# Products and sums of layer 0 kept in PSUM banks instead of SBUF tiles

### Which function is being tuned?

```python
h  = rms_norm(x, g_mix); z = h @ w_in          # GLU, retention, MLA and three gates
y_a, y_b, y_c = conv_branch(...), retention(...) @ w_ret_out, attention(...) @ w_mla_out
x = x + (g_a * y_a + g_b * y_b + g_c * y_c) @ w_out
hf = rms_norm(x, g_ffn)
x = x + (silu(hf @ w_gate) * (hf @ w_up)) @ w_down      # D_FF = 2816
pg = sigmoid(rms_norm(x, g_ple) @ w_ple_gate)
x = x + pg * (p_l @ w_ple_proj)
```

### Which lines change?

Four groups of values that VectorE wrote to SBUF tiles between two of its operations now stay in the PSUM bank that the chunk came in, or in banks 4 to 7, which were idle:

- gated sums (`gated_sum`): the product overwrites its bank; for mla_out the full sum stays there too, ScalarE reads `s_hi` from it, and VectorE's subtraction for `s_lo` moves between the chunks for the first four (`mix_split`).
- updates of x (`new_x`, in place of `add_to_x` and `split_x` after w_out, ffn_out and ple_proj): x is summed into `xT`, copied into the bank, and `h_lo` is taken from the bank chunk by chunk; only then is the bank counted free. The first stage of layer 1 takes its `h_lo` from there too.
- ffn_in: the sigmoid goes to bank 4 or 5, the "up" chunk is scaled in its own bank, and the product goes to bank 6 or 7, from where `a_hi` and `a_lo` are taken.
- The waits of TensorE and ScalarE go by the new counts.

```diff
@@ -657,10 +656,10 @@
                 h = (h_hi, h_lo)
                 s_ = (s_hi, s_lo)
 
-                def h_there(w):
-                    return lambda k: pe.wait_ge(h_low.s, h_low.at(l, w * KT + k + 1))
-
-                chunks("glu", range(2), h, h_there(0))
+                def freed(stage):
+                    return lambda k: pe.wait_ge(chunk_free.s, C[stage] + k + 1)
+
+                chunks("glu", range(2), h, lambda k: pe.wait_ge(h_low.s, h_low.at(l, k + 1)))
                 token_sums(l, 0)
                 chunks("glu", range(2, 8), h)
                 chunks("qk", range(8), h)
@@ -872,15 +871,15 @@
                 pe.wait_ge(mla_split.s, mla_split.at(l, 1))
                 for m in range(KT):
                     stream_chunk("mla_out", m, 4, (s_hi[:, 4:8, :], s_lo[:, 4:8, :]))
-                chunks("w_out", range(8), s_, lambda k: pe.wait_ge(mix_low.s, mix_low.at(l, k + 1)))
-
-                chunks("ffn_in", range(2), h, h_there(1))
+                chunks("w_out", range(8), s_, freed("mla_out"))
+
+                chunks("ffn_in", range(2), h, freed("w_out"))
                 token_sums(l, 1)
                 chunks("ffn_in", range(2, 2 * FT), h)
                 for m in range(KT):
                     stream_chunk("ffn_out", m, FT, (a_hi, a_lo), (lambda k: pe.wait_ge(ffn_low.s, ffn_low.at(l, k + 1))) if m == 0 else None)
 
-                chunks("ple_gate", range(2), h, h_there(2))
+                chunks("ple_gate", range(2), h, freed("ffn_out"))
                 token_sums(l, 2)
                 chunks("ple_gate", range(2, 8), h)
                 pe.wait_ge(p_low.s, p_low.at(l, 1))
@@ -1056,7 +1055,7 @@
                         chunk(C[stage] + m, [(B[stage] + m, k * P) for k in range(KT)], h, wait_k=wait_k if m == 0 else None)
 
 
-                wide_chunks("k", range(2), lambda k: pe.wait_ge(h_low.s, h_low.at(l, k + 1)))
+                wide_chunks("k", range(2), lambda k: pe.wait_ge(chunk_free.s, C0[l - 1]["ple_proj"] + k + 1))
                 token_sums(l, 0)
                 wide_chunks("k", range(2, 4))
                 pe.wait_ge(prepared.s, 2)
@@ -1358,6 +1357,8 @@
                 def split_x(w, gain, there):
                     for k in range(KT):
                         there(k)
+                        if w:
+                            act.wait_ge(x_kept.s, x_kept.at(l, (w - 1) * KT + k + 1))
                         copy(h_hi[:, k, :], xT[:, k, :], scale=col(l, gain, k)).then_inc(h_high.s, 1)
                         A((et if k < 4 else zt)[:, k % 4, :], xT[:, k, :], ACT.Square).then_inc(x_sq.s, 1)
                     act.wait_ge(x_sum.s, x_sum.at(l, w + 1))
@@ -1368,14 +1369,13 @@
                     cut_to(B[stage] + m + 1 + AHEAD)
                     act.wait_ge(chunk_free.s, C[stage] + m + 1)
                     out = gate[:, m, :] if stage in GATES else et[:, m % 4, :]
+                    if stage == "ffn_in":
+                        out = bank[4 + m // 2 % 2][:, 0:T]
                     sigmoid(out, et[:, m % 4, :], zt[:, m % 4, :]).then_inc(exp_ready.s, 1)
 
                 def in_there(k):
                     if k < AHEAD:
                         cut_to(B["glu"] + k + 1)
-                    if l:
-
-                        act.wait_ge(x_there.s, x_there.at(l - 1, k + 1 if k < 4 else KT))
 
                 split_x(0, "g_mix", in_there)
                 for c in range(CT):
@@ -1559,29 +1559,27 @@
                 for k in range(KT):
                     cut_to(B["mla_out"] + k // 2 + 1 + AHEAD)
                     act.wait_ge(mix_done.s, mix_done.at(l, k + 1 if k < 4 else KT))
-                    copy(s_hi[:, k, :], mix[:, k, :]).then_inc(mix_high.s, 1)
+                    copy(s_hi[:, k, :], bank[(C["mla_out"] + k) % 4][:, 0:T]).then_inc(mix_high.s, 1)
 
                 def out_there(k):
                     cut_to(B["w_out"] + k + 1 + AHEAD)
-                    act.wait_ge(chunk_free.s, C["w_out"] + k + 1)
 
                 split_x(1, "g_ffn", out_there)
                 for f in range(FT):
                     exps("ffn_in", 2 * f)
                     cut_to(B["ffn_in"] + 2 * f + 2 + AHEAD)
-                    act.wait_ge(ffn_a.s, ffn_a.at(l, f + 1))
-                    copy(a_hi[:, f, :], zt[:, 2 * f % 4, :]).then_inc(ffn_high.s, 1)
+                    act.wait_ge(chunk_free.s, C["ffn_in"] + 2 * f + 2)
+                    copy(a_hi[:, f, :], bank[6 + f % 2][:, 0:T]).then_inc(ffn_high.s, 1)
 
                 def down_there(m):
                     cut_to(B["ffn_out"] + -(-(m + 1) * FT // 8) + AHEAD)
-                    act.wait_ge(chunk_free.s, C["ffn_out"] + m + 1)
 
                 split_x(2, "g_ple", down_there)
                 act.wait_ge(p_loaded.s, p_loaded.at(l, DMA))
                 copy(p_hi[:, :, :], p_raw[:, :, :]).then_inc(p_high.s, 1)
                 for m in range(KT):
                     exps("ple_gate", m)
-                cut_to(B["ple_proj"] + 2 + AHEAD)
+                cut_to(B["ple_proj"] + 1 + AHEAD)
 
 
             def sample_query(l):
@@ -1675,7 +1673,7 @@
                 for k in range(KT):
                     if k < AHEAD:
                         cut_to(B["k"] + k + 1)
-                    act.wait_ge(x_there.s, x_there.at(l - 1, k + 1 if k < 4 else KT))
+                    act.wait_ge(x_kept.s, x_kept.at(l - 1, 2 * KT + k + 1))
                     copy(h_hi[:, k, :], xT[:, k, :], scale=col(l, "g_mix", k)).then_inc(h_high.s, 1)
                     A((et if k < 4 else zt)[:, k % 4, :], xT[:, k, :], ACT.Square).then_inc(x_sq.s, 1)
                 act.wait_ge(x_sum.s, x_sum.at(l, 1))
@@ -1895,13 +1893,29 @@
                 B, C = B0[l], C0[l]
                 tap_done = {}
 
-                def split_x(w, gain):
+                def split_x(gain):
                     for k in range(KT):
-                        v.wait_ge(h_high.s, h_high.at(l, w * KT + k + 1))
+                        v.wait_ge(h_high.s, h_high.at(l, k + 1))
                         stt(h_lo[:, k, :], xT[:, k, :], col(l, gain, k), h_hi[:, k, :].bitcast(F32), ALU.mult, ALU.subtract)\
                             .then_inc(h_low.s, 1)
-                    add_squares(l, w)
-                    v.wait_ge(x_root.s, x_root.at(l, w + 1))
+                    add_squares(l, 0)
+                    v.wait_ge(x_root.s, x_root.at(l, 1))
+
+                def new_x(stage, w, gain, l_next):
+
+                    for m in range(KT):
+                        c = C[stage] + m
+                        z = bank[c % 4][:, 0:T]
+                        v.wait_ge(chunk_ready.s, c + 1)
+                        if w == 3:
+                            tt(z, z, gate[:, m, :], ALU.mult).then_inc(dve_step.s, steps.one())
+                            settled()
+                        tt(xT[:, m, :], z, xT[:, m, :], ALU.add).then_inc(x_kept.s, 1)
+                        v.wait_ge(x_kept.s, x_kept.at(l, (w - 1) * KT + m + 1))
+                        v.tensor_copy(z, xT[:, m, :]).then_inc(dve_step.s, steps.one())
+                        settled()
+                        v.wait_ge(h_high.s, h_high.at(l_next, w % 3 * KT + m + 1))
+                        stt(h_lo[:, m, :], z, col(l_next, gain, m), h_hi[:, m, :].bitcast(F32), ALU.mult, ALU.subtract).then_inc(chunk_free.s, 1)
 
                 def take(stage, m):
 
@@ -1932,7 +1946,12 @@
                         sigmoid_there(stage, m - 4)
                     take(stage, m)
 
-                def gated_sum(stage, done=None, first=False):
+                def mix_split(m):
+
+                    v.wait_ge(mix_high.s, mix_high.at(l, m + 1))
+                    tt(s_lo[:, m, :], bank[(C["mla_out"] + m) % 4][:, 0:T], s_hi[:, m, :].bitcast(F32), ALU.subtract).then_inc(chunk_free.s, 1)
+
+                def gated_sum(stage, first=False, last=False):
                     for m in range(KT):
                         c = C[stage] + m
                         v.wait_ge(chunk_ready.s, c + 1)
@@ -1941,22 +1960,21 @@
                         if first:
                             tt(mix[:, m, :], bank[c % 4][:, 0:T], gate[:, m, :], ALU.mult).then_inc(chunk_free.s, 1)
                             continue
-                        tt(zt[:, m % 4, :], bank[c % 4][:, 0:T], gate[:, m, :], ALU.mult).then_inc(chunk_free.s, 1)
-                        v.wait_ge(chunk_free.s, c + 1)
-                        ins = tt(mix[:, m, :], mix[:, m, :], zt[:, m % 4, :], ALU.add)
-                        if done is not None:
-                            ins.then_inc(done.s, 1)
-                        else:
-                            ins.then_inc(dve_step.s, steps.one())
-                    settled()
-
-                def add_to_x(stage):
-                    for m in range(KT):
-                        c = C[stage] + m
-                        v.wait_ge(chunk_ready.s, c + 1)
-                        tt(xT[:, m, :], bank[c % 4][:, 0:T], xT[:, m, :], ALU.add).then_inc(chunk_free.s, 1)
-
-                split_x(0, "g_mix")
```

(76 more changed lines are left out.)

### What did one profiled run look like?

The page is one execution under the profiler, slowest core; times in us unless marked ns, Lnnn a source line. Parts: engine busy times, 40 slices in busy tenths (PEclk is TensorE's granted clock), DMA queues, the critical chain, the costliest instruction groups (busy, mean ns, idle before and its releaser), DMA issues.

```text
span 1223.9 us, 16503 instructions; the slowest of 8 cores (1207.8 to 1223.9 us)
## 1 busy us (share of the span) xinstructions
PE 1022.2 (84%) x6269; PEld 827.3 (68%) x6269; DVE 685.8 (56%) x1040; ACT 604.0 (49%) x1120; POOL 762.7 (62%) x568
## 2 busy tenths in 40 slices
PE   3967875999967799899999997789898898779865
PEld 3967875789954598899999997674444494322232
DVE  3698698342373452567774026914674665526564
ACT  3622434356445455556556446344567446334554
POOL 3874446049820015879999966647985526857897
PEclk9987776778987799999999998887677789789988
DMA  9942330344510014575666663428784406579973
GB/s 279 275 116 89 118 107 15 91 133 159 179 52 1 1 35 130 175 228 178 186 182 182 206 199 110 136 90 253 205 244 133 143 1 207 156 233 311 315 250 131
DMA packets 55959, 190.66 MB, mean 156 GB/s; under 512 B 8390, under 2 KB 11782, under 8 KB 55240
## 3 DMA queue, kind: packets, MB, share of 16 engines
q1 hardware_dynamic: 52808, 183.00, 48.7%
q0 software_dynamic: 288, 4.72, 1.1%
q10 hardware_dynamic: 2784, 1.89, 0.5%
HBM read 186.51 MB, written 3.07 MB: 155 GB/s over the span
## 4 chain that ended last, share of the span: by engine, by line
PE 49%; DVE 12%; ACT 7%; POOL 5%; DMA 4%; issue 3%; POOLq 0%; ACTq 0%; DVEq 0%
PE bank L602 11%; PE bank L603 11%; PE bank L604 11%; POOL w_lo L590 5%; DMA w_raw<-in_stream 4%; PE bank L1025 3%; PE bank L1010 2%; ACT w_hi L1308 2%; PE bank L1011 2%; PE bank L959 1%; DVE x_sel L2377 1%; PE bank L900 1%; ACT km L1308 1%; PE bank L910 1%; DVE mix L1946 1%
## 5 line engine op out<-in xcount | busy, mean ns | idle before, releaser
L590 POOL TENSOR_TENSOR w_lo<-w_raw,w_hi 128x512 fp32r<-128x512 f32 x562 | 760.4, 1386 | 441.4 <-ACT w_hi L1308 441.0
L1308 ACT ACTIVATE w_hi<-w_raw 128x1024 fp32r<-128x1024 f32 x295 | 307.2, 1051 | 229.3 <-DMA w_raw<-in_stream 108.6
L602 PE MATMUL bank<-h_hi,w_hi 128*128 128x258 f32 x1032 | 309.8, 300 | 45.4 <-POOL w_lo L590 20.5
L603 PE MATMUL bank<-h_lo,w_hi 128*128 128x258 f32 x1032 | 303.7, 294 | 0.0
L604 PE MATMUL bank<-h_hi,w_lo 128*128 128x258 f32 x1032 | 302.9, 293 | 0.0
L602 PEld LDWEIGHTS bank<-h_hi,w_hi 128*128 128x128 f32 x1032 | 209.1, 203 | 51.5 <-issue 19.5
L603 PEld LDWEIGHTS bank<-h_lo,w_hi 128*128 128x128 f32 x1032 | 210.0, 203 | 0.2
L604 PEld LDWEIGHTS bank<-h_hi,w_lo 128*128 128x128 f32 x1032 | 209.9, 203 | 0.0
L1910 DVE TENSOR_TENSOR zt<-bank,rstd 128x258 f32<-128x258 f32 x108 | 44.9, 420 | 92.6 <-PE bank L604 90.0
L1926 DVE SCALAR_TENSOR_TENSOR yconv<-u_ext,vecs,yconv 128x256 f32<-128x256 f32 x124 | 96.3, 825 | 0.6
L1010 PE MATMUL bank<-w_hi,h_halves 128*97 128x512 f32 (+1 forms) x113 | 55.7, 493 | 17.5 <-DVE h_halves L2349 8.9
(11 more groups left out here) (441 smaller groups left out, 1874.7 us busy)
## 6 DMA issues: line engine op xcount, KB each, us to landing
w_raw<-in_stream SPq DMA_DIRECT2D x331, 512.0 KB, 4.8
tab<-in_tab SPq DMA_DIRECT2D x1, 1734.0 KB, 22.4
xT<-in_x SPq DMA_DIRECT2D x1, 1032.0 KB, 6.6
uk<-in_uk SPq DMA_DIRECT2D x2, 512.0 KB, 5.7
uv<-in_uv SPq DMA_DIRECT2D x2, 512.0 KB, 8.0
out_ret_p<-ret_stage ACTq DMA_DIRECT2D x2, 512.0 KB, 7.2
uk_t<-in_ukt SPq DMA_DIRECT2D x2, 512.0 KB, 6.8
out_ckv_o<-ckvT ACTq DMA_DIRECT2D x2, 258.0 KB, 4.4
```

Source lines behind the costliest of these rows:

```text
L590: ins = pool.tensor_tensor(w_lo[n % RAW][:, half], w_raw[n % RAW][:, half], w_hi[SPLIT_NO[n] % HIGH][:, half].bitcast(F32), ALU.subtract)
L602: a = mm(out, w[0], rhs[0], start=first, stop=False)
L603: mm(out, w[0], rhs[1], start=False, stop=False)
L1308: return A(out, in_, ACT.Copy, **kw)
```

### How long did it take before?

| what | before |
|---|---|
| time, median of 3 (lowest to highest) | 1235.85 us (1235.14 to 1238.03) |
| profiled execution: its own time, span of the slowest core | 1225.66 us, 1223.9 us |
| busy: TensorE, VectorE, ScalarE, GpSimd | 1022.2, 685.8, 604.0, 762.7 us |
| VectorE, one input in PSUM: `zt<-bank,rstd` (line 1910), mean | 420 ns |
| `xT<-bank,xT` (line 1957), mean | 427 ns |
| VectorE, both inputs in SBUF, in ffn_in: lines 2195, 2198, 2186, mean | 1165, 1402, 962 ns |
| layer 0's `mix<-mix,zt` (line 1946), mean | 939 ns |
| ScalarE, one `h_hi` (line 1308, 128x258) | 0.51 us |
| first product of ple_proj on VectorE (line 2212) starts | 745.09 us |
| a chunk of w_out, from one `xT<-bank,xT` to the next | 2.9 us |

### What was predicted before the run?

It took TensorE to bound layer 0, idle only at the seams between stages; 2.5 + 1.5 + 1 + 1.3 = 6.3 us off 1235.85 gave 1229.5 us, between 1221 and 1238 us, faster by over 0.2% with 0.67.

### What happened to the run time?

About level: a run takes 0.47% less time than it did.

| what | before | after |
|---|---|---|
| time, median (lowest to highest), runs side by side | 1237.89 us (1234.01 to 1254.65) | 1233.14 us (1228.98 to 1268.08) |
| ratio after to before, 95% interval | | 0.9953 [0.9935, 0.9971] |
| VectorE, GpSimd busy | 685.8, 762.7 us | 624.3, 748.7 us |

The account below looks back on a forecast made before the run.

Parts of the forecast that it names:

- ffn_in's own gain counts nothing: ffn_in: most of VectorE's work gets shorter, but TensorE, busy 131.00 of 131 us, hides it; counted as nothing.
- Behind mla_out 2.5 us come back: End of mla_out: four of eight s_lo subtractions done earlier, so about 2.5 of TensorE's 3.53 us idle return.
- Behind w_out 1.5 us, behind ffn_out 1 us: w_out and ffn_out: h_lo subtractions made chunk by chunk under the matmuls gain about 1.5 and 1 us.
- the 8 us addition: Layer 0's end: one addition of 8.00 us, ending with GpSimd's 13.68 us run, vanishes with its product in PSUM.
- a serial chain of 2.0 us a chunk: Layer 0's end: product, sum, copy, subtraction in series, 16 us for eight chunks; only 1 to 1.5 us gained.
- the feared way to a slower kernel: Layer 0's end: copy into PSUM waits for GpSimd, chain 3 us a chunk, costing 8 to 10 us: 1240 us; slower 0.13.
- Its 5 us for the seams: Behind mla_out, w_out and ffn_out: gains of 2.5, 1.5 and 1 us from less TensorE idle time.
- the term for layer 0's end: Layer 0's end: 1.3 us in the sum, after the serial chain takes back most of the vanished 8 us.

### Why was the prediction right?

The forecast was 1229.5 us, 6.3 us less than before. Measured was a ratio of 0.9953 [0.9935, 0.9971], 5.8 us less. The main cause of the gain is that TensorE waits less for VectorE at the three seams behind mla_out, w_out and ffn_out. With both kernels on one chip, at a granted clock of 1.00, the same matmuls there took 2.2, 2.7 and 1.8 us less in one core, 6.6 us together; in the mean of all eight cores it was 7.2 us, about half of the 13.9 us by which the time fell there.

How far this is shown: each of the other parts alone left the time where it was (the feed-forward products 1.0008 [0.9983, 1.0033], layer 0's end 1.0012 [0.9990, 1.0034], ret_out's gated sum 1.0005 with a wide interval, 0.9937 to 1.0072), and the whole change without layer 0's end kept 0.9910 [0.9895, 0.9925]. The kernel with the seams and both later gated sums alone took 1239.53 us beside 1242.87 us on its chip, without an interval. The whole change with the seams put back was not run. On the chip of the measured result the profiles can't show the cause: the profile after is 3.6 us ahead (mean of the cores) already at ret_out's first product, where nothing that the change touches has run, and four of its cores ran at a lower clock than in the profile before.

Point by point:

- *ffn_in's own gain counts nothing, TensorE hides VectorE.* Held. With the feed-forward products alone in PSUM the ratio was 1.0008, although VectorE's work in a window of 110 us fell from 77.1 to 34.4 us and a GpSimd operation from 1408 to 1291 ns, at the same clock and for as many matmuls.
- *Behind mla_out 2.5 us come back.* Nearly: 2.2 us at the full clock. The last four subtractions still stand behind the last chunk, and two of their groups wait 0.45 and 0.74 us for ScalarE's s_hi. The last addition before them also became shorter with its input in PSUM, 0.43 us instead of 1.04; how much of the gain is order and how much is PSUM was not separated here.
- *Behind w_out 1.5 us, behind ffn_out 1 us.* Right mechanism, both sized too small: 2.7 and 1.8 us at the full clock. The forecast took TensorE's idle time (1.91 and 1.48 us) as the most to be had. But while VectorE handed out h_lo piece by piece, the matmuls in between were stretched too: behind w_out 135.78 us busy before and 134.96 after, for the same 1126 matmuls. With h_lo taken from SBUF in the new order and no copy into PSUM, both stages took the same time as with it (150.13 and 28.0 us, in four cores at the lower clock), so here the order gains and not the place.
- *At layer 0's end the 8 us addition vanishes, but a serial chain of 2.0 us a chunk keeps the gain to 1.3 us.* The chain took 1.94 us a chunk, 15.57 us instead of 17.25, so 1.7 us up to the last h_lo. (The parts named in the forecast add up to 1.8 us; the rest is the wait of 0.18 us for ScalarE's h_hi and the short gaps between operations.) In a core in which the old additions take turns with GpSimd instead of one waiting for 8 us, layer 1 had its h_full tile 29.2 us after the first product, against 33.9 us with the chain, so there the change costs 4.7 us. What the part is worth in the end can't be told from zero: alone it gave 1.0012 [0.9990, 1.0034]; taken out of the whole change it moved the time from 1205.15 to 1206.87 us, with overlapping intervals. The copy from SBUF into PSUM, the feared way to a slower kernel, never waited: 0.43 us beside a GpSimd run of 22.48 us. Had the chain needed 3 us a chunk, 24 us against the 17.3 of before would have cost 6.7 us by the profile, less than the 8 to 10 that the forecast put on it.
- *What the forecast left out: the gated sum at ret_out.* It had the same pattern, an addition of two SBUF tiles beside a long GpSimd run, and the change removes it too. On one chip five of eight cores had an addition of 13.0 to 14.5 us there, and the stage cost 3.0 us in the mean over its least; in the profile that the forecast went by it was one core in eight. What it is worth in time stays open: that part alone gave 1.0005 [0.9937, 1.0072], and the whole change without it 0.9926 [0.9858, 0.9994].
- *What it did not foresee: how much the gain depends on the clock.* The same two kernels gave 0.9953 on one chip and 0.9889 [0.9873, 0.9905] on another. Part of this is the seams themselves. In four cores whose granted clock was about 0.81 in the dense stages, the three seams gave 3.6 us (0.4, 2.7 and 0.5) instead of 7.2, and w_out's own step took 0.4 us more. Behind ffn_out, in one of these cores, TensorE had 0.87 with the old seam and 0.81 with the new one, without idle time: the lower clock takes back more than half of the 1.0 us of idle time that went. In the profile after on the first chip the three seams won 3.7 us (medians of cores 0 to 3), and w_out's and ffn_out's own steps lost 1.2 and 1.5 us to stretches at a clock of 0.81. Whether the change lowered the clock there or the moment did stays open, since kernels whose seams were as before had the same 0.81 on a third chip. So does where on the second chip the rest came from: of the 15.2 us between the two profiles 7.2 lie at the seams, 4.2 ahead of mla_out and 3.2 in layer 1, whose code is unchanged.

The forecast thus has the right mechanism at the seams, but that its sum came within 0.5 us of the measured gain is in part luck. Its 5 us for the seams lie between the 7.2 us at full clock and the 3.6 at the lower one, two of its terms were too small by 1.2 and 0.8 us, the term for layer 0's end can't be found in the time, one stall was left out, and on another chip the same change gave 13.9 us.

### What carries over to other kernels?

Where two engines work a stage off in two passes (all sums, then all low parts), the second pass stands in front of the next stage's first matmul; done chunk by chunk under the matmuls it cost TensorE no idle time here. At the full clock it gave back more than the idle time shown (2.7 us for 1.84), since the matmuls between the pieces had been stretched too; at the lower clock a TensorE without gaps was granted less clock behind ffn_out, and about half of the gain was left. So the clock belongs beside every such estimate. An operation with one input in PSUM kept its 0.43 us beside a busy GpSimd, while one with two SBUF inputs took 1.0 to 1.4 us or waited out a whole run; it is worth moving only where it holds up the path, and not in a stage in which TensorE is busy throughout. Look at every core for a single very long operation, as the one core shown may be among those that were spared.

### What did the runs show of the hardware?

- VectorE's wait for GpSimd can last until a whole run of GpSimd operations ends. The addition of two SBUF tiles at ret_out took 14.50 us, until a run of 26 operations (32.45 us, 1.25 us each) was over, while other additions of the same execution took turns with GpSimd at about 1.05 us, and in other cores of it at up to 1.56 us. Which of the two happens changes from core to core and from chip to chip. The Trainium skill, page "SBUF — State Buffer", section "Who interferes with whom", says that an instruction of VectorE with at most one SBUF input, outside the two-port modes, does not contend with GpSimd; the trace agrees, with 0.43 us for the copy into PSUM and for the sum beside a GpSimd run of 22.48 us. It also says that the ports the two engines share are an exclusive lock, held for the whole instruction by whichever issues first; here one GpSimd operation is 1.25 us and the wait 14.50, so by the measurement VectorE can be blocked for many operations in a row.
- TensorE's granted clock had a level between half and full. Behind 3.9 us of idle time it was 0.50, the lower of its two levels (1.2 of 2.4 GHz), for 4 us, 0.89 in the next 4 and then 1.00 again. In stretches where it had been busy without a gap it was 0.81, in ffn_in for a window of 110 us on one chip; on another chip all eight cores had 1.00 in the same stage of 135 us, as densely filled. The Trainium skill, page "TensorE: Matmul & The Clock Gate", section "Seeing it yourself", tells of a peak-current limit that takes a whole die to 13/16 of the clock; 13/16 is 0.8125, and the 0.81 of the rows agrees with it.
- A granted clock of 0.81 lengthened dense stages by about 11%: the 170 matmuls from ret_out's first to its last product took 20.15 us at 1.00 and 22.40 us at 0.81, and the 1126 matmuls from w_out's last sum to ffn_out's first 134.96 and 150.13 us, with TensorE busy throughout each time. The ratio of the clocks alone would give 23% (an estimate, 1 over 0.81).
- Chips can differ by more than this change moves the time: the kernel before took 1219.02, 1237.89, 1239.00 and 1242.87 us (medians) in the four sets of runs, and the change was worth 0.47% in one of them and 1.1% in another.
